# Group 0's columns in another order, q and gates on fewer of them, and the samples' products in column quarters

## What was changed

In group 0 the columns now lie as samples (0 to 15), tokens (16 to 527), meta (528 to 543). `q`, `ga` and `gb` take columns 0 to 527, two matmuls of 264; `f` and `u` still take all 544, and their two banks are evicted by two activations, one for the tokens and one for samples and meta, into the old order. The normed special rows are written to a tile `hs` of their own and copied from there into the two ends of `hT[0]`; the products `v` and `og` of the special rows read `hs`. In group 3 the samples' output projection becomes 16 matmuls into four quarters of the array, in banks 4 and 5, whose four results VectorE adds to the input one by one during the first units of `up`; the store of these rows is due ten time steps later instead of one. In the last `down` the matmul with `sel` is gone: VectorE copies the first quarter and adds the other three, and the final norm of these rows follows at once.

```diff
         l0 = pk[:, 308:312]
         l1 = pk[:, 312:316]
         gon = pk[:, 316:317]
-        sel = pk[:, 320:336]
         ident_b, (b_idb,) = keep(128, BF16)
         smask, (b_smask,) = keep(528, BF16)
         st, b_st = keep(64, F32, 8)
...
         osT = osT.rearrange("p (h t) -> p h t", h=4)
         v_sp, (b_vsp,) = keep(512, BF16)
         sog_sp, (b_sogsp,) = keep(512, BF16)
+        hs, (b_hs,) = keep(256, BF16)
+        hs = hs.rearrange("p (k n) -> p k n", k=8)
 
 
         o_qp = take(8704)
...
         r_rt = [region(o_sr + 2112 * i, 2112) for i in range(2)]
         rt = [view(o_sr + 2112 * i, 528, F32) for i in range(2)]
 
+
+        special = hT[0].rearrange("p k (a b) -> p k a b", b=16)[:, :, 0::33, :]
+
         psT = ps[:, 7, :].bitcast(BF16).rearrange("p (k n) -> p k n", k=8)
         b_pT = [b_ps[7], b_ps[7]]
 
...
                     P.add("sp", lambda h: h.dma_start_transpose(out=dst, in_=xo), reads=[bxo], writes=[bdst], dma=True)
                     return
                 o, bo = transposes(xo, rows, [bxo])
-                tt(dst, o, gmix.unsqueeze(2).to_broadcast([128, 8, rows]), ALU.mult, [bo, b_pk], [bdst])
+                if rows == 32:
+                    tt(hs, o, gmix.unsqueeze(2).to_broadcast([128, 8, 32]), ALU.mult, [bo, b_pk], [b_hs])
+                    P.add("dve", lambda h: h.tensor_copy(out=dst, in_=hs.rearrange("p k (a b) -> p k a b", a=2)), reads=[b_hs], writes=[bdst])
+                else:
+                    tt(dst, o, gmix.unsqueeze(2).to_broadcast([128, 8, rows]), ALU.mult, [bo, b_pk], [bdst])
             return scaled, fin
 
 
...
             H = hT[g % 2]
             bH = r_hT[g % 2].bufs
             base = 32 if g == 0 else 0
+            hbase = 16 if g == 0 else 0
             allc = (0, 544) if g == 0 else (0, 512)
-            dcol = 0 if g == 0 else 32
+            dcol = 16 if g == 0 else 32
+
+            def f_or_u(dst, b, bdst, func, **kw):
+
+                j = b_ps.index(b[0])
+                a = ps[:, j:j + 2, :].rearrange("p a n -> p (a n)")
+                act(dst[:, 32:544].rearrange("p (a n) -> p a n", a=2), a[:, 16:1008].rearrange("p (a n) -> p a n", n=496)[:, :, 0:256], func, b, bdst, **kw)
+                act(dst[:, 0:32].rearrange("p (a n) -> p a n", a=2), a.rearrange("p (a n) -> p a n", n=256)[:, 0::3, 0:16], func, b, bdst, **kw)
             last = g == 3
             yc = 528 if last else 512
 
             def hfm(blk, m, evac):
                 W = wblk[SLOT[blk]]
-                fm(lambda k: W[:, k, m * 128:(m + 1) * 128], 8, lambda k, c, n: H[:, k, c:c + n], allc, evac, bH + r_w[SLOT[blk]].bufs)
+                cols = allc if g > 0 or blk in ("f", "u") else (0, 528)
+                fm(lambda k: W[:, k, m * 128:(m + 1) * 128], 8, lambda k, c, n: H[:, k, c:c + n], cols, evac, bH + r_w[SLOT[blk]].bufs)
 
             def u_q(m):
                 def ev(o, b, v2):
                     act(v2(q32[:, m, dcol:544]), o, AF.Silu, b, [r_q.bufs[m]])
                     tl.later(1.5, lambda: prep_q(m))
                     if g == 0:
-                        P.add("dve", lambda h: h.tensor_copy(out=sq[:, m, :], in_=q32[:, m, 0:16]), reads=[r_q.bufs[m]], writes=[b_sq])
+                        P.add("dve", lambda h: h.tensor_copy(out=sq[:, m, :], in_=q32[:, m, 16:32]), reads=[r_q.bufs[m]], writes=[b_sq])
                 hfm("q", m, ev)
 
             def u_f(m):
                 def ev(o, b, v2):
-                    act(v2(T1[m][:, dcol:544]), o, AF.Sigmoid, b, r_T1[m].bufs, scale=-1.0)
                     if g == 0:
+                        f_or_u(T1[m], b, r_T1[m].bufs, AF.Sigmoid, scale=-1.0)
                         sample_f(m)
+                    else:
+                        act(v2(T1[m][:, dcol:544]), o, AF.Sigmoid, b, r_T1[m].bufs, scale=-1.0)
                 hfm("f", m, ev)
 
             def u_tm(blk, t, evac):
                 W = wblk[SLOT[blk]]
                 if t < 0:
-                    tm(lambda k: H[:, k, 0:32], 8, lambda k: W[:, k, :], 32, evac, [bH[4]] + r_w[SLOT[blk]].bufs)
+                    tm(lambda k: hs[:, k, :], 8, lambda k: W[:, k, :], 32, evac, [b_hs] + r_w[SLOT[blk]].bufs)
                 else:
-                    c = base + 128 * t
+                    c = hbase + 128 * t
                     tm(lambda k: H[:, k, c:c + 128], 8, lambda k: W[:, k, :], 128, evac, [bH[t]] + r_w[SLOT[blk]].bufs)
 
             def u_v(t):
...
             def u_u(m):
                 def ev(o, b, v2):
                     i = m if g == 0 else m % 2
-                    act(v2(uext[i][:, dcol:544]), o, AF.Copy, b, r_u[i].bufs)
+                    if g == 0:
+                        f_or_u(uext[i], b, r_u[i].bufs, AF.Copy)
+                    else:
+                        act(v2(uext[i][:, dcol:544]), o, AF.Copy, b, r_u[i].bufs)
                     pool_u(g, m, i)
                 hfm("u", m, ev)
 
             def gate(blk, m, dst, bdst, gs, bgs):
                 def ev(o, b, v2):
 
-                    act(v2(dst[:, 0:allc[1]]), o, AF.Sigmoid, b, bdst)
+                    act(v2(dst[:, 16:544] if g == 0 else dst[:, 0:512]), o, AF.Sigmoid, b, bdst)
                     if g == 0:
-                        P.add("pool", lambda h: h.tensor_copy(out=gs[:, m, :], in_=dst[:, 0:16]), reads=bdst, writes=[bgs])
+                        P.add("pool", lambda h: h.tensor_copy(out=gs[:, m, :], in_=dst[:, 16:32]), reads=bdst, writes=[bgs])
                     if last:
                         P.add("pool", lambda h: h.tensor_copy(out=dst[:, 512:528], in_=gs[:, m, :]), reads=[bgs], writes=bdst)
                 hfm(blk + str(m // 4), m % 4, ev)
...
                 rows = 128 if t < 4 else 16
                 c = 128 * t
                 X, bX = xi[t]
+                if t == 4:
+
+                    def mm(h):
+                        for k in range(8):
+                            for hf in range(2):
+                                j = 32 * (k % 4)
+                                i = h.matmul(ps[j:j + 16, 4 + hf, :], lhsT=mT[:, k, 512:528], rhs=wo[:, k, hf * 512:(hf + 1) * 512], start=(k < 4), stop=(k >= 4))
+                        return i
+                    P.add("pe", mm, reads=r_wo.bufs + r_mT.bufs, writes=b_ps[4:6])
+                    Xv = X[0:16, :].rearrange("p (a n) -> p a n", a=2)
+                    for j in range(4):
+                        tl.later(2 + 2 * j, lambda j=j: tt(Xv, ps[32 * j:32 * j + 16, 4:6, :], Xv, ALU.add, b_ps[4:6] + bX, bX))
+                    return
 
                 def ev(o, b):
                     tt(X[0:rows, half * 512:(half + 1) * 512], o, X[0:rows, half * 512:(half + 1) * 512], ALU.add, b + bX, bX)
...
                     U(u_o0, 2.0)
                 else:
                     U(lambda: u_o(t, 0))
-                    U(lambda: u_o(t, 1))
-                tl.later(1, lambda t=t: h2_a(t))
+                    if t < 4:
+                        U(lambda: u_o(t, 1))
+                tl.later(10 if t == 4 else 1, lambda t=t: h2_a(t))
 
         def load_wup(j):
             activate(r_wup[j])
...
 
         def mk(t):
             if t < 0:
-                return rms1(xr[i_sp], r_x[i_sp].bufs + [b_meta], 32, 4, hT[0][:, :, 0:32], r_hT[0].bufs[4], False, None, True)
-            return rms1(x0[t], r_x0[t].bufs, 128, t, hT[0][:, :, 32 + 128 * t:160 + 128 * t], r_hT[0].bufs[t], False, (xn0[t], r_xn0[t].bufs[0]), t < 3)
+                return rms1(xr[i_sp], r_x[i_sp].bufs + [b_meta], 32, 4, special, r_hT[0].bufs[4], False, None, True)
+            return rms1(x0[t], r_x0[t].bufs, 128, t, hT[0][:, :, 16 + 128 * t:144 + 128 * t], r_hT[0].bufs[t], False, (xn0[t], r_xn0[t].bufs[0]), t < 3)
 
         def warm(n):
 
...
         def down(g):
 
             seq = [0, 4, 1, 2, 3] if g == 3 else [0, 1, 2, 3]
-            pend = []
             for n, t in enumerate(seq):
                 rows = 128 if t < 4 else 16
                 c = 128 * t
...
                             return x
                         P.add("pe", mm, reads=r_aT.bufs[f0:f1] + [r.bufs[0] for r in r_wdn[f0:f1]], writes=[b_ps[b + half] for half in hs])
                 x1load(rows_of.index((g, t)) + 1)
-                while pend:
-                    pend.pop(0)()
                 halves = [[Buf("half")], [Buf("half")]]
 
                 def out(hs, rows=rows, xi=xi, bx=bx, bst=bst, s_=s_, t=t, r0=r0, src=None, bsrc=None, k=3):
...
                         P.add("sp", lambda h, c0=c0, c1=c1: h.dma_start(out=dst[:, c0:c1], in_=xi[0:rows, c0:c1]), reads=bw, dma=True, is_output=True)
                 if t == 4:
                     activate(r_cp)
-                    P.add("act", lambda h, b=b: h.activation(out=cp.rearrange("p (a n) -> p a n", a=2), in_=ps[:, b:b + 2, :], func=AF.Copy), reads=[b_ps[b], b_ps[b + 1]], writes=r_cp.bufs)
-
-                    def fin16(out=out, fin=fin):
-                        pb = banks(2)
-
-                        def mm(h):
-                            for half in range(2):
```

(14 more changed lines are left out.)

## The program it belongs to

```python
meta = jnp.broadcast_to(meta_tokens[None], (B, 16, 1024))
xp = jnp.concatenate([meta, x_prompt], axis=1)
# _layer:
z = _rmsnorm(x, g_mix) @ w_in
u, q, f, v, og, ga, gb = jnp.split(z, offs, axis=-1)      # 512 each, ga and gb 1024
ya = (pooled_windows_of(u) @ w_pool * pool_scale) @ w_a
fg = lb + (1 - lb) * sigmoid(f)                            # forget gate, k = 1 - fg
S, o = _hgrn(S0, silu(q), 1 - fg, v, log(fg))              # state 4 x 128 x 128
yb = (_rmsnorm(o, g_onorm) * silu(og)) @ w_b
x = x + (sigmoid(ga) * ya + sigmoid(gb) * yb) @ w_out
x = x + square(relu(_rmsnorm(x, g_mlp) @ w_up)) @ w_down
# final
y_prompt = _rmsnorm(xp, g_final)[:, 16:]
y_sample = _rmsnorm(xs, g_final)
```

## Where the time went without the edit

| | |
|---|---|
| median time | 899.73 us (899.59 to 899.88, 3 runs) |
| profiled execution, its time | 899.98 us |
| its span, slowest core | 898.4 us (cores 894.7 to 898.4) |
| granted TensorE clock, mean of each core | 0.996 or more of full speed |
| TensorE matmul busy | 866.9 us, 96% |
| VectorE busy | 418.2 us, 47% |
| ScalarE busy | 354.4 us, 39% |
| GpSimd busy | 122.1 us, 14% |
| chain that ended last | TensorE 86%, VectorE 4%, ScalarE 4%, issue 4%, DMA 1% |

### One profiled run, no edit

How to read it: one execution, slowest core, us unless ns; L and a number is a source line. 1 busy time by engine, 2 the same in 40 slices (tenths; PEclk the granted TensorE clock), 3 DMA queues, 4 the chain that set the end, 5 groups by cost and what they waited for, 6 DMA issues and landing times.

```text
span 898.4 us, 14902 instructions; the slowest of 8 cores (894.7 to 898.4 us)
## 1 busy us (share of the span) xinstructions
PE 866.9 (96%) x4864; PEld 449.6 (50%) x4945; DVE 418.2 (47%) x695; ACT 354.4 (39%) x625; POOL 122.1 (14%) x190
## 2 busy tenths in 40 slices
PE   4999999999999999999999999999999999999996
PEld 2667654444444444465444444444444444688443
DVE  4574565777487676754544114441144412234122
ACT  3654536564465627541333313332233312233222
POOL 4113320244004511243000000000000000000000
PEclk9999999999999999999999999999999999999999
DMA  9999952448414768978999042200420011200121
GB/s 173 163 169 197 185 144 102 124 120 192 165 47 136 177 192 177 171 106 121 217 204 181 7 137 80 63 1 24 117 94 0 1 47 48 74 1 1 34 67 67
DMA packets 91463, 97.24 MB, mean 108 GB/s; under 512 B 37725, under 2 KB 72157, under 8 KB 91372
## 3 DMA queue, kind: packets, MB, share of 16 engines
q1 hardware_dynamic: 67404, 65.88, 25.7%
q0 software_dynamic: 23984, 30.41, 23.9%
HBM read 92.35 MB, written 26.11 MB: 132 GB/s over the span
## 4 chain that ended last, share of the span: by engine, by line
PE 86%; DVE 4%; issue 4%; ACT 4%; DMA 1%; POOL 0%; DVEq 0%; ACTq 0%; SPq 0%; POOLq 0%
PE ps L595 48%; PE ps L1357 24%; PE ps L607 8%; ACT arena L573 3%; PE ps L1054 2%; DVE arena L576 1%; DVE arena L676 1%; DVE arena L696 1%; DMA arena<-xp 1%; PE ps L621 1%; PE ps L1246 1%; PE ps L906 0%; PE ps L762 0%; PE ps L779 0%; PE ps L1355 0%
## 5 line engine op out<-in xcount | busy, mean ns | idle before, releaser
L595 PE MATMUL ps<-arena 128*128 128x512 bf16 (+2 forms) x2675 | 489.8, 338 | 7.0 <-ACT arena L573 2.4
L595 PEld LDWEIGHTS ps<-arena 128*128 128x128 bf16 x2720 | 261.0, 98 | 211.9 <-issue 16.0
L573 ACT ACTIVATE arena<-ps 128x512 f32<-128x512 f32 (+7 forms) x318 | 185.8, 597 | 293.7 <-PE ps L595 205.9
L573 ACT ACTIVATE arena<-arena 128x1024 bf16<-128x1024 f32 (+6 forms) x234 | 152.2, 666 | 243.4 <-DVE arena L1371 167.6
L1357 PE MATMUL ps<-arena 128*128 128x512 bf16 x1003 | 220.6, 379 | 1.2 <-issue 0.2
L576 DVE TENSOR_TENSOR arena<-arena 128x512 bf16<-128x512 f32 (+6 forms) x214 | 146.4, 691 | 134.7 <-ACT arena L573 125.6
L1357 PEld LDWEIGHTS ps<-arena 128*128 128x128 bf16 x1024 | 100.0, 98 | 121.4 <-issue 1.3
L576 DVE TENSOR_TENSOR arena<-ps,arena 128x512 f32<-128x512 f32 (+4 forms) x153 | 105.9, 708 | 74.2 <-PE ps L595 17.4
L607 PE MATMUL ps<-arena 128*128 128x512 bf16 (+2 forms) x469 | 106.6, 379 | 0.9 <-issue 0.3
L1371 DVE SCALAR_TENSOR_TENSOR arena<-ps,arena 128x1024 f32<-128x1024 f32 (+2 forms) x18 | 22.0, 1222 | 152.5 <-PE ps L1357 138.2
L576 POOL TENSOR_TENSOR arena<-arena 128x512 f32<-128x512 bf16 (+7 forms) x78 | 77.8, 1004 | 74.7 <-DMA arena<-sth 23.6
(11 more groups left out here) (97 smaller groups left out, 237.1 us busy)
## 6 DMA issues: line engine op xcount, KB each, us to landing
arena<-xp SPq DMA_DIRECT2D x32, 512.0 KB, 6.7
arena<-w_in POOLq DMA_DIRECT2D x9, 1024.0 KB, 20.5
x1d<-arena SPq DMA_DIRECT2D x16, 512.0 KB, 5.2
arena<-w_up POOLq DMA_DIRECT2D x8, 1024.0 KB, 12.7
arena<-x1d SPq DMA_DIRECT2D x16, 512.0 KB, 4.6
y_p<-arena SPq DMA_DIRECT2D x15, 512.0 KB, 2.9
arena<-w_down POOLq DMA_DIRECT2D x5, 1024.0 KB, 25.5
h2d<-arena SPq DMA_DIRECT2D x16, 256.0 KB, 4.6
```

The lines of the kernel that those rows point to most:

```text
L573: P.add("act", lambda h: h.activation(out=out, in_=in_, func=func, **kw), reads=reads, writes=writes)
L595: i = h.matmul(ps[:, bb, 0:m], lhsT=wfn(k), rhs=rfn(k, c, m), start=(k == 0), stop=(k == K - 1))
```

## Forecast, written ahead of the run

The prediction took TensorE, busy 96% of the span, to bound the kernel. Its terms, -2.7 - 1.9 - 1.1 + 0.7 = -5.0 us, gave 894.7 us, range 893.3 to 896.5, with 0.93 for faster by over 0.2%.

## Measured

Run time went down by 0.54%.

The kernel takes 895.23 us (median of 6 runs) where before it took 899.99 us in the same comparison, 4.76 us less. The ratio is 0.9946 with a 95% interval of 0.9933 to 0.9959: faster by more than 0.2%. The profiled execution took 894.95 us, its slowest core 893.3 us, the eight cores 889.7 to 893.3 us. The kernel times in this and the following sections are medians of fast runs: in some executions of the same kernel the cores of one die show a lower granted clock than the others and take longer (one such run after the change took 1066.32 us), and these are left out.

What follows compares the result with a forecast made beforehand.

Steps and rivals of the forecast that it cites:

- TensorE's queue bounds the kernel, so what leaves its leaves the end: Whole kernel: TensorE is busy 96% of the span, so work leaving its queue should shorten the end almost in full.
- The output projection in quarters: Samples' output projection: 16 matmuls of 16 rows fall from 3.6 us to about 0.9 us, saving 2.7 us.
- The float32 matmul with the 0/1 matrix: Matmul with `sel`: its 1.9 us on TensorE disappear; five VectorE operations run beside the next 64 matmuls.
- 320 matmuls with eight columns less: Group 0, 20 of 28 blocks: 272 to 264 columns at full pace, 3.4 ns per eight columns, saves 1.1 us.
- The other estimate in the prediction: Same 320 matmuls in group 0: the groups' mean paces, 126 against 117 ns, would give 2.8 us; the smaller was taken.
- What is added: Eight more ScalarE activations and a VectorE copy at the start; second evictions delay the meta transposes by perhaps 0.7 us.
- The strongest way to the other side: Chain of `f`: eight second evictions at 0.65 us plus the 0.74 us copy, together 5.9 us, giving 899.9 us; no separate chance.

## Review

### Why the prediction was right

The forecast was 5.0 us less; the kernel takes 4.76 us less, 895.23 us. The main cause is TensorE time taken out of a queue almost without gaps: 2.56 us from the samples' output projection and 1.92 us from the float32 matmul that summed the quarters of the samples' last product. Both were undone by themselves, and each brought its time back.

- **TensorE's queue bounds the kernel, so what leaves it leaves the end.** Right. With the output projection put back into one quarter of the array alone, the kernel took 898.31 us, 3.1 us more than the 895.23 us of the whole change; with the float32 matmul put back alone, 897.26 us, 2.0 us more. In the stages of TensorE these are 2.56 and 1.92 us. Of the rest of the first, 0.36 us is a longer wait in the last `up`; what is left lies within the intervals.
- **The output projection in quarters, forecast at -2.7 us.** Right in mechanism: 16 matmuls of 16 rows took 3.62 us in one quarter and 1.05 us in four, in the same banks. The forecast carried the pace of 64 such matmuls, 3.64 us or 57 ns each, over to 16, which go at 66 ns; so 2.56 us instead of 2.7. The Trainium skill, "TensorEngine Tiling (Array Packing)", section "Overview", gives up to four times the speed where a dimension is 32 or less. These runs show 3.4 times.
- **The float32 matmul with the 0/1 matrix, forecast at -1.9 us.** Right: 1.92 us. VectorE's operations in its place, four and not the five of the forecast, end before the next tile needs the engine.
- **320 matmuls with eight columns less, forecast at -1.1 us.** Right to the size: multiplying the meta columns again cost 1.0 us in group 0, and a run of 32 matmuls went from 3.87 to 3.76 us, 3.4 ns each. The other estimate in the prediction, 2.8 us from the mean paces of 126 ns (272 columns) and 117 ns (264), was rightly set aside, but a lower clock is the smaller part of that difference. On cores at full clock the 272-column group still takes 55.0 us, 123 ns each, against 56.3 on the slowest core. There 64 in a row take 7.57 us, 118 ns each, and a block of 16 by itself 2.01 us, 126 ns each: such means compare runs of different lengths.
- **What is added, forecast at +0.7 us.** Right in place, somewhat too large. Two evictions cost 0.25 us of ScalarE more than one for each block. The meta transposes come 0.34 us later, and with the wait for ScalarE of the first block of `q` behind them the stage loses about 0.5 us: 1.0 us of columns leave a net 0.46 us. That this loss comes from the evictions is read from the timelines; no run took them out. Columns and evictions together give little: alone they made a kernel of 899.55 us where before took 900.08, not told apart from no change by the time.
- **The strongest way to the other side**, a whole 0.65 us of the chain for each of the eight second evictions and 0.74 us for the copy of the special rows, did not come about: a second eviction of 32 columns adds 0.25 us, the copy takes 0.23 us, and of the eight evictions' 2.0 us about 0.5 reach TensorE.

Two small terms were not foreseen, and that they nearly cancel is luck. Groups 1 to 3 are 0.20 us shorter: one wait in group 3 is 0.42 us instead of 0.63. With the meta columns multiplied again the 0.20 us are back on five of the eight cores; why is open. And `up` and `down` are 0.27 us longer: in the last `up` the third unit waits for ScalarE 0.83 us instead of 0.55, and 1.19 us with the projection in one quarter. There ScalarE is on the norm of the previous tile, which it starts 0.43 us after VectorE's result instead of 0.15. Why it does was not tried and stays open.

### What to carry to other kernels

A product with few output rows on a saturated TensorE is a place to look, however small: here matmuls with 16 output rows and 512 streamed columns took 0.23 us each, as long as those with 128 rows (0.22 us), and splitting the contraction over the array's quarters made 16 of them 3.4 times as fast, for three more additions of 1.2 us on VectorE, which was busy for 48% of the span. Summing such quarters with a float32 matmul cost 1.9 us of TensorE, which the additions on VectorE did not. Leaving out 2,560 columns was worth 1.0 us here, and the layout with more evictions gave about half of it back.

### What the runs showed that was not expected

In group 0 some cores lose 1.6 us to TensorE's clock, and not the same ones each time. The mean granted clock of 77 to 86 us was 0.81 on five of the eight cores before, and 1.00 on the others. The columns are the stretch, its us, the busy us of PE, PEld, DVE, ACT and POOL with their instructions, the granted clock, the DMA share and GB/s. Core 0 of the kernel before, and then core 2:

```profile
77.00:86.00 9.00, 8.51 (x59) 6.28 (x59) 2.82 (x8) 2.81 (x5) 2.47 (x4) 0.81 1.06 234
```

```profile
77.00:86.00 9.00, 9.00 (x88) 7.28 (x88) 4.79 (x11) 3.27 (x7) 3.53 (x6) 1.00 1.18 230
```

What the engine did before the clock fell is in the timeline of PE of core 0:

```profile
78.99 1.92 PE L861 MATMUL ps<-arena 120*128 120x8 f32 x16 [0.43 <-ACT arena L573]
80.77 0.60 PE L849 MATMUL ps<-arena 128*16 128x128 f32 x4
...
82.64 3.33 PE L595 MATMUL ps<-arena 128*128 128x272 bf16 x16
```

and the same work on core 2, up to the same block of a gate, at full clock:

```profile
76.87 1.92 PE L861 MATMUL ps<-arena 120*128 120x8 f32 x16 [0.43 <-ACT arena L573]
78.65 0.60 PE L849 MATMUL ps<-arena 128*16 128x128 f32 x4
...
80.20 2.01 PE L595 MATMUL ps<-arena 128*128 128x272 bf16 x16
```

Sixteen float32 matmuls of eight columns and four small transposes, behind short waits, come first; then a block of 16 matmuls takes 3.33 us instead of 2.01, partly at the lower of the two levels, 1.2 instead of 2.4 GHz. Core 2 had the same work behind the same wait and kept its clock, so these rows do not show what decides. After the change two cores of eight showed it in the profiled run, with only the columns changed three, with the meta columns multiplied again two, with the output projection in one quarter and with the float32 matmul back five each. It belongs to none of these kernels alone, and the slowest core of the profiled runs had it both before (core 0) and after (core 1), so fewer drops do not explain why the second of these two runs is faster. But it widens a comparison of that stage over all cores: the plain medians from the meta transposes to the first output projection, 76.69 us before and 74.30 us after, would have put 2.4 us to the columns. On cores at full clock they are 75.11 and 74.29 us, 0.8 us apart.
